# Expert down products of a two-block transformer: rows of v as the moving operand, sums by token

### What is the reference?

```python
def peer(xn, w_q, sub_keys, u, v):
    q = (t @ w_q).reshape(n_tok, PEER_HEADS, 2, PEER_DKEY // 2)
    sc = jnp.einsum('thpd,hpnd->thpn', q, sub_keys)
    # top 16 of the sums of the two keys, for each token and head: eidx, gate
    hid = jax.nn.gelu(jnp.einsum('td,thkd->thk', tc, u[ec]), approximate=False)
    return jnp.einsum('thk,thkd->td', gc * hid, v[ec])
```

### Which lines change?

The operands of the down products change places: 128x128 blocks of the weighed hidden values are stationary, one for each 128 tokens, and the rows of v are the moving operand, 512 columns at a time. A chunk has 12 matmuls of 512 columns in place of 24 of 256. The four banks of acc then hold sums by token (128 tokens x 512 features each). At the end of each expert layer ScalarE copies the two banks of the first 128 tokens to SBUF and VectorE those of the second (by_token, in the space of gate_b), TensorE transposes them in 16 blocks of 128x128, and VectorE adds the results to stream.

```diff
+    STAGES += [(f"back{_l}", K)]
...
+        by_token = gate_b.rearrange("p k t -> p (k t)").rearrange("p (t d) -> p t d", t=NT)
...
                     pe.wait_ge(lo_ready, i * slots + (n + 1))
-                    for k in range(K):
-                        mm = product3(pe, acc[:, k // 2, (k % 2) * S:(k % 2 + 1) * S], n, k, weighed[:, 0, e % 4, :], weighed[:, 1, e % 4, :],
-                                      e == 0 and k % 2 == 0, e == CHUNKS - 1, skip_group_check=True)
+                    m = n % RING
+                    for t in range(NT):
+                        by_hi, by_lo = [weighed[:, x, e % 4, t * P:(t + 1) * P] for x in range(2)]
+                        for x, (tokens, rows) in enumerate(((by_hi, ring_hi), (by_hi, ring_lo), (by_lo, ring_hi))):
+                            for half in range(2):
+                                mm = pe.matmul(acc[:, 2 * half + t, :], tokens, rows[:, m, half * 512:(half + 1) * 512],
+                                               start=(e == 0 and x == 0), stop=(e == CHUNKS - 1 and x == 2), skip_group_check=True)
                     mm.then_inc(chunk_used, 1)
...
+                for c in range(K):
+                    w = W0[f"back{l}"] + c
+                    wait_bank(pe, w)
+                    for t in range(NT):
+                        pe.wait_ge(*(first_turned, 2 * l + c // 4 + 1) if t == 0 else (second_turned, 2 * l + c // 4 + 1))
+                        mm = pe.transpose(work[:, w % 4, t * P:(t + 1) * P], by_token[:, t, c * P:(c + 1) * P], ident)
+                    mm.then_inc(bank_done[w % 4], 1)
...
+                act.wait_ge(chunk_used, (l + 1) * CHUNKS)
+                for half in range(2):
+                    act.activation(by_token[:, 0, half * 512:(half + 1) * 512], acc[:, 2 * half, :], ACT.Copy).then_inc(first_turned, 1)
...
-            norm(2, XS, lambda k: (stream_block, k + 1))
+            norm(2, XS, after("back0"))
...
                 dve.wait_ge(chunk_used, c0 + CHUNKS)
+                for half in range(2):
+                    dve.tensor_copy(by_token[:, 1, half * 512:(half + 1) * 512], acc[:, 2 * half + 1, :]).then_inc(second_turned, 1)
                 for k in range(K):
-                    dve.tensor_tensor(stream[:, k, XS], stream[:, k, XS], acc[:, k // 2, (k % 2) * S:(k % 2 + 1) * S], ALU.add).then_inc(stream_block, 1)
-                dve.wait_ge(stream_block, K * (l + 1))
+                    w = W0[f"back{l}"] + k
+                    dve.wait_ge(*done(w))
+                    dve.tensor_tensor(stream[:, k, XS], work[:, w % 4, 0:S], stream[:, k, XS], ALU.add).then_inc(bank_free[w % 4], 1)
+                for k in range(K - 4, K):
+                    dve.wait_ge(*freed(W0[f"back{l}"] + k))
                 dve.engine_nop().then_inc(stream_ready, 1)
```

More of the change, by code:

```diff
@@ L388, in build @@
         branch_ready = sem("branch_ready")
+        first_turned, second_turned = sem("first_turned"), sem("second_turned")
         gate_done, gate_free = sem("gate_done"), sem("gate_free")
@@ L1251, in _ @@
             peer(1)
-            norm(4, XS, lambda k: (stream_block, K + k + 1))
+            norm(4, XS, after("back1"))
             act.wait_ge(meta_in, 16)
-            norm(5, ALL, lambda k: (stream_block, 2 * K + k + 1))
+            norm(5, ALL, lambda k: (stream_block, k + 1))
             feed_forward(1, ALL)
```

### What does the profiler show before the change?

How to read it: one execution, slowest core, us unless ns; L and a number is a source line. 1 busy time by engine, 2 the same in 40 slices (tenths; PEclk the granted TensorE clock), 3 DMA queues, 4 the chain that set the end, 5 groups by cost and what they waited for, 6 DMA issues and landing times. The chain is left out here.

```text
span 2679.6 us, 57758 instructions
## 1 busy us (share of the span) xinstructions
PE 2586.2 (97%) x21894; PEld 2524.7 (94%) x21894; DVE 1944.9 (73%) x3972; ACT 1182.8 (44%) x1738; POOL 107.8 (4%) x64
## 2 busy tenths in 40 slices
PE   8899999999999999999999999999989999989999
PEld 7789999999999999999999999999989998758999
DVE  6678986667886787789966668966876547556663
ACT  4455554444454434455544443544344335434442
POOL 0024000000000000061000000000000000000000
PEclk9989999999999999999999999999999999989999
DMA  5334445555345554544355554355535553433454
GB/s 206 118 125 152 149 142 184 184 184 185 134 144 185 186 183 164 176 156 160 115 189 183 185 183 162 108 194 186 185 121 180 174 166 133 95 107 133 163 183 151
DMA packets 120708, 429.55 MB, mean 160 GB/s; under 512 B 14690, under 2 KB 16738, under 8 KB 120176
## 3 DMA queue, kind: packets, MB, share of 16 engines
q1 hardware_dynamic: 118464, 420.65, 45.1%
q0 software_dynamic: 2096, 6.93, 1.4%
HBM read 423.79 MB, written 3.74 MB: 160 GB/s over the span
## 5 line engine op out<-in xcount | busy, mean ns | idle before, releaser
L432 DVE TENSOR_TENSOR ring_lo<-ring,ring_hi 128x1024 fp32r<-128x1024 f32 (+1 forms) x759 | 921.1, 1217 | 510.4 <-ACT ring_hi L426 508.3
L426 ACT ACTIVATE ring_hi<-ring 128x1024 fp32r<-128x1024 f32 (+1 forms) x799 | 830.6, 1051 | 486.8 <-PE acc L440 383.3
L438 PE MATMUL work<-normed_hi,ring_hi 128*128 128x256 f32 (+1 forms) x3344 | 961.5, 288 | 33.6 <-DVE normed_lo L1303 19.8
L439 PE MATMUL work<-normed_lo,ring_hi 128*128 128x256 f32 (+1 forms) x3344 | 952.1, 285 | 0.0
L440 PE MATMUL work<-normed_hi,ring_lo 128*128 128x256 f32 (+1 forms) x3344 | 944.5, 282 | 0.0
L438 PEld LDWEIGHTS work<-normed_hi,ring_hi 128*128 128x128 f32 x3344 | 639.8, 191 | 39.0 <-issue 21.7
L440 PEld LDWEIGHTS work<-normed_hi,ring_lo 128*128 128x128 f32 x3344 | 635.8, 190 | 0.0
L439 PEld LDWEIGHTS work<-normed_lo,ring_hi 128*128 128x128 f32 x3344 | 635.1, 190 | 0.7
L439 PE MATMUL acc<-weighed,ring_hi 128*128 128x256 f32 x2048 | 575.5, 281 | 0.0
L438 PE MATMUL acc<-weighed,ring_hi 128*128 128x256 f32 x2048 | 575.3, 281 | 0.0
L440 PE MATMUL acc<-weighed,ring_lo 128*128 128x256 f32 x2048 | 574.6, 281 | 0.0
(11 more groups left out here) (216 smaller groups left out, 2451.5 us busy)
## 6 DMA issues: line engine op xcount, KB each, us to landing
ring<-in_u SPq DMA_DIRECT2D x256, 512.0 KB, 3.2
ring<-in_v SPq DMA_DIRECT2D x256, 512.0 KB, 3.2
ring<-in_ffn_in SPq DMA_DIRECT2D x88, 512.0 KB, 3.2
ring<-in_query SPq DMA_DIRECT2D x32, 512.0 KB, 3.1
ring<-in_ffn_out SPq DMA_DIRECT2D x32, 512.0 KB, 4.4
ring<-in_even_in SPq DMA_DIRECT2D x28, 512.0 KB, 3.6
ring<-in_odd_in SPq DMA_DIRECT2D x24, 512.0 KB, 3.2
ring<-in_mix_in SPq DMA_DIRECT2D x19, 512.0 KB, 3.2
```

Source lines behind the costliest of these rows:

```text
L426: act.activation(ring_hi[:, n % RING, 0:width], ring[:, n % RING, 0:width], ACT.Copy).then_inc(hi_ready, 1)
L432: eng.tensor_tensor(ring_lo[:, n % RING, 0:width], ring[:, n % RING, 0:width], ring_hi[:, n % RING, 0:width].bitcast(F32), ALU.subtract).t ...
L438: pe.matmul(out, w_hi, hi, start=start, stop=False, **more)
L439: pe.matmul(out, w_hi, lo, start=False, stop=False, **more)
```

### How fast was the old version?

| | |
|---|---|
| time, median of 3 runs | 2677.22 us (2676.3 to 2680.53) |
| the profiled execution's own time | 2681.35 us |
| its span | 2679.6 us |
| mean granted TensorE clock | 0.982 |
| PE busy | 2586.2 us (97%), 21894 matmuls |
| PEld busy | 2524.7 us (94%), 21894 weight loads |
| DVE busy | 1944.9 us (73%) |
| ACT busy | 1182.8 us (44%) |
| DMA | 429.55 MB, mean 160 GB/s |

### What was expected?

The prediction took TensorE to bound the kernel where the change acts. Its terms summed as 2677 - 32 (matmuls left out) + 4 (layer ends) = 2649 us; it predicted 2648 us, range 2638 to 2664.

### What happened to the run time?

About level: a run takes 0.27% less time than it did.

| | before | after |
|---|---|---|
| time, median of 9 runs each | 2677.51 us (2674.87 to 2680.53) | 2669.67 us (2668.45 to 2673.93) |
| span of the profiled execution | 2679.6 us | 2669.1 us |
| matmuls | 21894 | 18854 |

The ratio of the times is 0.9973, with a 95% interval of 0.9963 to 0.9983: faster by 5 to 10 us, not by 29.

What follows compares the result with a forecast made beforehand.

Steps and rivals of the forecast that it cites:

- 10.5 ns for each matmul left out, 32 us in all: Expert down products: about 10.5 ns belong to each matmul, not its columns; 3072 left out save 32 us on the path.
- The rival that was named, a 512-column matmul that costs just two of 256: Down products: halving the matmuls saves nothing, layer ends lose 3 to 4 us each, giving 2684 us; no separate chance given.
- VectorE still fits: Down stage: VectorE needs 2.46 us a chunk, against TensorE's 2.82 us before and about 2.70 after.
- The ends of the layers, 2 us each: Two layer ends: copies and transposes delay the first sum some 1.5 us; eight sums at 0.41 us or transpose pace; 4 us total.

### Why was the prediction wrong?

Here weighed is the rounded weighed hidden values, ring_hi the high part of a weight chunk (the rows of v in a down product) and normed_hi the high part of the normed activations. The swap means that blocks of weighed are loaded and rows of v streamed, where it was the other way round before.

**The main cause of the measured 8 us.** It is which operand is loaded and which is streamed, and not the width. The swap gave about 12 us and the width about 1, and the new work at the ends of the two layers took back about 3. With the operands swapped, but 24 matmuls of 256 columns a chunk as before the change, the kernel took 2672.44 us, or 2671.13 and 2670.05 us in two other orders. These are 0.9977, 0.9967 and 0.9967 of the kernel before as run beside them. The change itself, with 512 columns, came to 0.9973 (2669.67 against 2677.51 us). A chunk of the stages of down products alone took 2.840 us before, and 2.800 us with swapped operands at 256 and at 512 columns alike. In the kernel before, another order of the same matmuls changed nothing (2680.62 us, ratio 1.0001).

**The step that failed: 10.5 ns for each matmul left out, 32 us in all.** The prediction took a 256-column matmul of 117.6 ns to be columns at nearly a cycle each and some 25 cycles of the matmul's own, and counted 3072 times the latter as saved. From the first to the last down product the two layers gave back 13.3 us in all. Of that the width gave about 1 us: a pair of an up and a down product went from 5.633 to 5.626 us between 256 and 512 columns, 144 pairs in two layers, and the 112 chunks of down products alone gave nothing that shows. The other 12 us are the swap: swapped at 256 columns, the first to the last down product of a layer took 638.55 and 638.56 us, against 644.59 in both layers before. In a quiet stretch, with weighed loaded and ring_hi streamed, 512 columns took 233.3 ns and 256 columns 116.7 ns: exactly half. For this pair there is nothing of the matmul's own to save.

**Where the 10.5 ns came from.** The two windows that were read, with products of 256 and of 272 columns, gave 282 and 294 cycles. That is 12 cycles for 16 columns, three quarters of a cycle each, and a line through the two would leave 90 cycles to the matmul; a full cycle for each column left the 25. Both counts were off: the count of a window also holds the two or three matmuls under way at its edge, more per us in a short window. The 256-column down products really started 118.3 ns apart (2.840 us over 24), not 117.6, and the 272-column products 125.0 ns, not 122.7, as ten steps of the timeline after the change show (1.25 us from the first to the last of these lines):

```profile
2040.03 0.29 PE L441 MATMUL work<-normed_hi,ring_hi 128*128 128x272 f32 x1
...
2041.28 0.29 PE L442 MATMUL work<-normed_lo,ring_hi 128*128 128x272 f32 x1
```

The right distances give the same picture, a cycle for each column and 28 cycles besides, but they belong to different operands. Products of 256 columns alone range from 116.7 to 120.0 ns with the pair of operands. That spread is half of the step from 256 to 272 columns, so no line through the two tells what 512 columns cost.

**By type.** In a stretch where the other engines waited, float16 matmuls started 55.8, 109.2 and 215.8 ns apart at 128, 256 and 512 columns, fp32r ones 111.7, 118.3 and 231.8 ns (normed_hi loaded, ring_hi streamed). The Trainium skill, TensorE: Matmul & The Clock Gate, section "Wait — 56ns, not 53.3ns?", gives N / 2.4 GHz and about 2.5 ns for a matmul of N columns once the clock is up; worked out, that is 55.8, 109.2 and 215.8 ns. The float16 blocks agree within 0.1 ns; the fp32r blocks do not. By that rule the change would have saved 2.5 ns x 3072, about 7.7 us (an estimate from that page); that this is near the measured 8 us is chance, since the width gave about 1 us.

**The rival that was named, a 512-column matmul that costs just two of 256, was true** for the operands that the change uses. It was priced at 2684 us because the prediction gave the swap itself no effect, and because it went with 3 to 4 us lost at each layer's end. That the swap was put at nothing was the second miss.

**VectorE still fits: right.** It is busy for 35.53 of 40 us in the down stage after the change, and PE has no idle time there.

**The ends of the layers, 2 us each: right in size.** The copies and the first transposes put the first sum off by 1.2 us, where 1.5 was forecast. The eight sums take 2.73 us as before, not 0.41 us each, which is how long one lasts and not how far apart they start. The rest of the delay is that TensorE's first work for the next norm stands behind the last transpose. The next layer's first product comes 2.1 us later after the first expert layer (11.02 against 8.89 us from the last down product's start) and 2.2 us later after the second. Behind the first, part is won back: from that first product on, the granted clock stays at 0.50 (the 1.2 GHz level) for another 6.2 us before the change and 3.8 us after it, and 200 products on, the delay is 0.9 us. The prediction had not reckoned with the clock.

**The sum.** 13.3 us less in the stages and 3.1 us more at the ends (0.9 and 2.2) is 10.2 us; the profiled executions differ by 10.5 us in span, the medians by 7.8, with an interval of 5 to 10 us.

### What carries over to other kernels?

Before a cost per instruction is multiplied by thousands, measure it where width alone changes and the operands stay; a comparison of two neighbouring widths of different stages holds no such number. When a change alters several things at once (operands, order, width), a variant with the old width and the new operands takes one run and may move the credit entirely. The starts of an engine that acts once a chunk give the time of a chunk to a few ns, where the counts of a window are off by the instructions at its edges.

### What was not expected of the hardware?

- The distance of fp32r matmuls of 256 columns depends on the pair of tensors that is loaded and streamed: 116.7, 117.5, 118.3 to 118.4 and 120.0 ns in nine pairs, with all other engines still. At a granted clock of 1.00 these are 280, 282, 284 and 288 cycles.
- At 512 columns the order is another: loading from ring_hi while ring_hi streams was among the dearest pairs at 256 columns (120.0) and is the cheapest of three at 512 (226.7 ns, against 233.3 with weighed loaded). For this pair 256 columns more cost 106.7 ns, a cycle each, and 13.3 ns are the matmul's own: what the prediction assumed of the down products is there, but with other operands.
- In fp32r, 128 columns cost 111.7 ns and 256 columns 118.3 (normed_hi loaded, ring_hi streamed, each with its own block); in float16 55.8 and 109.2. For this pair, halving the width of an fp32r matmul from 256 columns buys next to nothing.
